# One transformer layer on eight cores: second norm's modulation by feature quarter, a wider weight ring, smaller last units

### What is the reference?

```python
cond = silu(c)
sh1, sc1, g1, sh2, sc2, g2 = split(cond @ ada_w + ada_b, 6)      # ada_w 2048 x 12288
h = rmsnorm(x, ln1_g) * (1.0 + sc1) + sh1
o = swa_sink_mixer(h, w_qkv, ...)                                # w_qkv 2048 x 3072
x = x + g1 * (o @ w_o)                                           # w_o 2048 x 2048
h = rmsnorm(x, ln2_g) * (1.0 + sc2) + sh2
x = x + g2 * (square(relu(h @ mlp_w1)) @ mlp_w2)                 # 2048 x 8192, 8192 x 2048
```

### What does the change do?

- The ada groups are paired anew: G1 by two quarters, then SC2 and SH2 of one feature quarter in one group. The `w_o` units stand in one run without ada units between them.
- After `w_o` come the groups of quarters 1 to 3 of the second norm, and between them units of four blocks of `w1`, one feature quarter at a time, each block in its own PSUM bank. The hidden blocks are transposed in banks 6 and 7.
- The norm's scale and its transpose are one matmul with a diagonal matrix; ScalarE modulates straight from PSUM, where GpSimd did.
- The ring has eight slots and is filled by transfers of two units, 16 KB to a partition; `stream` holds all full units in order. 
- The last units are three halves and two quarters, of which the first two need the last but one hidden block; the output is gated and stored in three parts.
- The last ada group (G2) is spread over hidden blocks 0, 1, 2, 3, 5, 7, 9 and 11.

```diff
-RING = 6
+RING = 8
+PAIR = 2
 SPLIT_HI, SPLIT_LO = 3, 2
 
 
 SH1, SC1, G1, SH2, SC2, G2 = range(6)
-ADA = ([((SH1, q), (SC1, q)) for q in range(DB)] + [((G1, q), (SC2, q)) for q in range(DB)]
-       + [((SH2, q), (SH2, q + 1)) for q in range(0, DB, 2)] + [((G2, q), (G2, q + 1)) for q in range(0, OB, 2)])
+ADA = ([((SH1, q), (SC1, q)) for q in range(DB)] + [((G1, q), (G1, q + 1)) for q in range(0, DB, 2)]
+       + [((SC2, q), (SH2, q)) for q in range(DB)] + [((G2, q), (G2, q + 1)) for q in range(0, OB, 2)])
 NADA = len(ADA)
-LATE = (1, 2, 3, 4, 5, 6)
-A_G1, A_SH2, A_G2 = DB, 2 * DB, 2 * DB + DB // 2
+A_G1, A_NORM2 = DB, DB + DB // 2
+A_G2 = A_NORM2 + DB
...
+LAST, HALF = FB - 1, UK // 2
+TAIL = ((LAST - 1, 0, HALF, 1), (LAST - 1, HALF, UK, 1), (LAST, 0, HALF, 1), (LAST, HALF, HALF + 1, 1), (LAST, HALF + 1, UK, 1))
+OUT = ((0, UW), (UW, UW + UW // 2), (UW + UW // 2, OWN))
+assert OB == 2
...
+EARLY = 4
+GATE_AFTER = (0, 1, 2, 3, 5, 7, 9, 11)
...
-    a = [u for g in range(A_G1, A_G2) for u in ada(g)]
+    a = [u for g in range(A_G1, A_NORM2 + 1) for u in ada(g)]
     queries = [("qkv", cb, kq) for cb in range(QB + 2, QKV_BLOCKS) for kq in range(KQ)]
     for w in start(3) + queries[:KQ]:
         s += [w, a.pop(0)]
-    s += queries[KQ:] + [a.pop(0) for _ in range(2 * AU)]
-    for cb in range(DB):
-        for kq in range(KQ):
-            s += [a.pop(0), ("wo", cb, kq)]
-    late = iter(ada(A_G2))
-    for j in range(FB):
-        w = [("w1", j, kq) for kq in range(KQ)]
-        if j == 0:
-            s += a + w[:2] + [next(late)] + w[2:] + [next(late)]
-        else:
-            before = [s.pop()] if j == FB - 1 else []
-            s += w + before + [("w2", j - 1, ob) for ob in range(OB)]
-        if j in LATE:
-            s.append(next(late))
-    return s + [("end", ob, half) for ob in range(OB) for half in range(2)]
+    s += queries[KQ:] + a
+    s += [("wo", cb, kq) for cb in range(DB) for kq in range(KQ)]
+    for q in range(KQ - 1):
+        a, w = ada(A_NORM2 + 1 + q), [("w1", j, q) for j in range(EARLY)]
+        lead = 4 if q == 0 else 3
+        s += a[:lead] + w[:1] + a[lead:6] + w[1:2] + a[6:] + w[2:]
+    s += [("w1", j, KQ - 1) for j in range(EARLY)]
+    gate = ada(A_G2)
+    def w2(j):
+        return [("w2", j, ob) for ob in range(OB)] + ([gate.pop(0)] if j in GATE_AFTER else [])
+    for kq in range(KQ):
+        s += [("w1", EARLY, kq)] + w2(kq)
+    for j in range(EARLY + 1, LAST):
+        s += [("w1", j, kq) for kq in range(KQ)] + w2(j - 1)
+    before = s.pop()
+    s += [("w1", LAST, kq) for kq in range(KQ)] + [before, ("w2", LAST - 1, 0), ("w2", LAST, 0)]
+    assert not gate
+    return s + [("end", e, 0) for e in range(len(TAIL))]
...
+def w1_bank(j):
+    return j if j < EARLY else j % 2
...
-            for n, (kind, i, j) in enumerate(STREAM):
+            for n in range(0, FULL, PAIR):
                 if n >= RING:
-                    sp.wait_ge(unit_done, n - RING + 1)
-                if kind == "end":
-                    src = w2_d[FB - 1, i, :, UNIT // 2 * j:UNIT // 2 * (j + 1)]
-                else:
-                    src = source[kind][i, j]
-                sp.dma_start(raw_of(n), src).then_inc(raw_in[n % RING], 16)
-            for ob in range(OB):
-                sp.wait_ge(y_ok, ob + 1)
-                sp.dma_start(out[:, UW * ob:UW * (ob + 1)], y[:, ob, :]).then_inc(y_out, 16)
-            sp.wait_ge(y_out, 16 * OB)
+                    sp.wait_ge(unit_done, n - RING + PAIR)
+                slots = raw[:, n % RING:n % RING + PAIR, :]
+                sp.dma_start(flat(slots), stream_d[n // PAIR]).then_inc(raw_in[n % RING // PAIR], 16)
+            for n in range(FULL, len(STREAM)):
+                row, at = tail_at(n - FULL)
+                sp.wait_ge(unit_done, n - RING + 1)
+                sp.dma_start(raw_of(n), tail_d[row, :, at:at + UW * chunks(n)]).then_inc(tail_in[n - FULL], 16)
+            for o, (c0, c1) in enumerate(OUT[:-1]):
+                sp.wait_ge(y_ok, o + 1)
+                sp.dma_start(out[:, c0:c1], y[:, c0:c1]).then_inc(y_out, 16)
+            sp.wait_ge(y_out, 16 * len(OUT))
...
                 if kind == "w1":
                     pe.wait_ge(act2_ok, j + 1)
-                    if j == 0 and i >= 2:
-                        pe.wait_ge(relu_ok, i - 1)
-                    banks = (i % 2,)
+                    if j == 0 and i >= EARLY:
+                        pe.wait_ge(relu_ok, i - EARLY + 1 if i < EARLY + 2 else i - 1)
+                    banks = (w1_bank(i),)
                 if kind == "w2":
                     pe.wait_ge(hid_ok, i + 1)
                     sides, banks = [(hid_hi[:, i % 2, :, :], hid_lo[:, i % 2, :, :])], (4 + j,)
-                    first, last = i == 0, False
+                    first, last = i == 0, i == LAST
                 if kind == "end":
-                    pe.wait_ge(hid_ok, FB)
-                    part = slice(UK // 2 * j, UK // 2 * (j + 1))
-                    sides, banks = [(hid_hi[:, (FB - 1) % 2, part, :], hid_lo[:, (FB - 1) % 2, part, :])], (4 + i,)
-                    first, last = False, j == 1
+                    src, k0, k1, ob = TAIL[i]
+                    pe.wait_ge(hid_ok, src + 1)
+                    sides, banks = [(hid_hi[:, src % 2, k0:k1, :], hid_lo[:, src % 2, k0:k1, :])], (4 + ob,)
+                    first, last = False, src == LAST and k1 == UK
...
-            for g in range(A_G1 + 2, A_G2 - 1):
-                upto(ADA_END[g])
-                ada_sum(g)
+            upto(AT["wo", 0, 0])
+            ada_sum(A_NORM2)
             upto(WO_END)
-            for q in range(DB):
-                pe.wait_ge(x1n_ok, q + 1)
-                transposes(q, x1n[:, q, :]).then_inc(x1t_mm, 1)
-            upto(AT["w1", 0, 0] + 1)
-            ada_sum(A_G2 - 1)
+            def turn_x1(q):
+                if q:
+                    pe.wait_ge(full2_ok, q)
+                for i in range(UK):
+                    mm = pe.matmul(ps[:, 6, P * i:P * (i + 1)], x1[:, UW * q + P * i:UW * q + P * (i + 1)], diag_2[:, :],
+                                   start=True, stop=True)
+                mm.then_inc(x1t_mm, 1)
+            pe.wait_ge(diag_2_ok, 1)
+            turn_x1(0)
+            for q in range(1, KQ):
+                upto(ADA_END[A_NORM2 + q] + 2)
+                ada_sum(A_NORM2 + q)
+                turn_x1(q)
...
-            act.wait_ge(x1_rs_ok, 1)
-            for q in range(DB):
-                act.activation(x1n[:, q, :], x1[:, UW * q:UW * (q + 1)], ACT.Copy, scale=x1_stat[:, 2:3]).then_inc(x1n_ok, 1)
-            for q in range(DB):
+            for cb in range(DB):
+                upto(min(AT["wo", cb, KQ - 1] + 4, WO_END))
+                square_x1(cb)
+            def modulate_2(q):
                 act.wait_ge(x1t_mm, q + 1)
-                act.copy(xt[:, UK * q:UK * (q + 1), 0:TOK], ps[:, q, :].rearrange("p (k n) -> p k n", k=UK)).then_inc(
-                    x1t_ok, 1)
-            def high_part_2(q):
+                act.wait_ge(cols_taken, cols_before(A_NORM2 + q + 1))
+                for i in range(UK):
+                    k, sh = UK * q + i, KC * COL_SEC[SH2] + UK * q + i
+                    ins = act.activation(xt[:, k, 0:TOK], ps[:, 6, P * i:P * (i + 1)], ACT.Identity, scale=scale[:, 1, k:k + 1],
+                                         bias=mod[:, sh:sh + 1])
+                ins.then_inc(full2_ok, 1)
                 act.wait_ge(full2_ok, q + 1)
                 act.copy(act_hi[:, UK * q:UK * (q + 1), 0:TOK], xt[:, UK * q:UK * (q + 1), 0:TOK]).then_inc(act2_hi_ok, 1)
 
-            high_part_2(0)
-            high_part_2(1)
-            upto(AT["w1", 0, 2] + 1)
-            high_part_2(2)
-            high_part_2(3)
+            modulate_2(0)
+            for q in range(1, KQ):
+                upto(ADA_END[A_NORM2 + q] + 3)
+                modulate_2(q)
...
+            upto(WO_END + 1)
+            dve.wait_ge(x1_rs_ok, 1)
+            dve.tensor_scalar(diag_2[:, :], ident[:, :], x1_stat[:, 2:3], None, ALU.mult).then_inc(diag_2_ok, 1)
 
             def low_norm_2(q):
                 dve.wait_ge(act2_hi_ok, q + 1)
@@ -857,32 +912,40 @@
                 dve.tensor_tensor(act_lo[:, part, 0:TOK], xt[:, part, 0:TOK], act_hi[:, part, 0:TOK].bitcast(F32),
                                   ALU.subtract).then_inc(act2_ok, 1)
 
-            upto(MLP_AT)
+            upto(WO_END + 2)
             low_norm_2(0)
-            low_norm_2(1)
-            upto(AT["w1", 0, 1] + 1)
-            take_cols(A_G2 - 1)
-            upto(AT["w1", 0, 2] + 1)
-            low_norm_2(2)
-            low_norm_2(3)
+            for q in range(1, KQ):
+                upto(ADA_END[A_NORM2 + q] + 3)
+                take_cols(A_NORM2 + q)
+                upto(ADA_END[A_NORM2 + q] + 4)
+                low_norm_2(q)
...
+            def gate_2(o):
+                c0, c1 = OUT[o]
+                if o:
```

(183 more changed lines are left out.)

42 lines of the change are left out of this document (24 added, 18 removed).

### Where does the old version spend its time?

One profiled execution on the slowest core, in us unless ns is written; L12 is line 12 of the kernel. 1 busy time (PEld: TensorE's weight loads), 2 busy tenths in 40 slices (PEclk: granted clock), 3 DMA queues, 4 the chain that ended last, 5 costly groups with the idle time before them and its releaser, 6 DMA issues.

```text
span 721.6 us, 6729 instructions; the slowest of 8 cores (715.9 to 721.6 us)
## 1 busy us (share of the span) xinstructions
PE 591.6 (82%) x2532; PEld 460.0 (64%) x2532; DVE 558.0 (77%) x425; ACT 329.3 (46%) x330; POOL 52.3 (7%) x49
## 2 busy tenths in 40 slices
PE   4499999898677759677663789998898999999997
PEld 4388878686455537445452667665677677777775
DVE  2885877877759997877878679877777778777777
ACT  3013131145453313333314266666556677777774
POOL 0020212050101000000006300000000000000000
PEclk9557777889999756897965899999998999999999
DMA  8999999999999999999999899999999999999993
GB/s 276 340 344 339 338 331 341 334 342 339 328 339 334 342 338 341 343 338 346 343 338 341 272 296 317 344 344 343 340 331 337 340 344 340 327 346 340 342 344 122
DMA packets 33260, 237.52 MB, mean 329 GB/s; under 512 B 3878, under 2 KB 3910, under 8 KB 4684
## 3 DMA queue, kind: packets, MB, share of 16 engines
q1 hardware_dynamic: 32976, 235.48, 96.4%
q10 hardware_dynamic: 252, 1.61, 0.8%
HBM read 236.56 MB, written 0.52 MB: 329 GB/s over the span
## 4 chain that ended last, share of the span: by engine, by line
DMA 39%; PE 24%; DVE 17%; issue 8%; ACT 8%; POOL 3%; POOLq 0%; SPq 0%; ACTq 0%; DVEq 0%
DMA raw<-in_w 18%; DMA raw<-in_wo 9%; DVE w_lo L677 9%; ACT w_hi L504 7%; DMA raw<-in_ada 6%; PE ps L326 6%; PE ps L332 6%; PE ps L327 6%; DMA raw<-in_qkv 5%; DVE acc L696 5%; PE ps L354 3%; POOL xt L907 2%; PE ps L401 2%; PE ps L413 1%; DVE acc L690 1%
## 5 line engine op out<-in xcount | busy, mean ns | idle before, releaser
L677 DVE TENSOR_TENSOR w_lo<-raw,w_hi 128x2048 fp32r<-128x2048 f32 (+1 forms) x138 | 309.9, 2259 | 121.8 <-ACT w_hi L504 107.4
L504 ACT CAST w_hi<-raw 128x2048 fp32r<-128x2048 f32 (+1 forms) x138 | 257.6, 1882 | 234.3 <-DMA raw<-in_qkv 113.6
L326 PE MATMUL ps<-w_hi,act_hi 128*128 128x512 f32 x448 | 195.0, 435 | 58.5 <-ACT w_hi L504 51.6
L696 DVE SCALAR_TENSOR_TENSOR acc<-raw,cond,acc 128x1024 f32<-128x1024 f32 x154 | 189.6, 1281 | 6.6 <-DMA raw<-in_ada 5.3
L327 PE MATMUL ps<-w_hi,act_lo 128*128 128x512 f32 x448 | 191.0, 426 | 0.0
L326 PEld LDWEIGHTS ps<-w_hi,act_hi 128*128 128x128 f32 x448 | 93.6, 209 | 90.2 <-issue 62.0
L332 PE MATMUL ps<-w_lo,act_hi 128*128 128x512 f32 x448 | 130.9, 420 | 6.4 <-DVE w_lo L677 6.0
L332 PEld LDWEIGHTS ps<-w_lo,act_hi 128*128 128x128 f32 x448 | 88.9, 203 | 36.0 <-DVE w_lo L677 17.5
L327 PEld LDWEIGHTS ps<-w_hi,act_lo 128*128 128x128 f32 x448 | 94.0, 210 | 19.9
L326 PE MATMUL ps<-w_hi,hid_hi 128*128 128x512 f32 x128 | 51.5, 403 | 1.3 <-ACT w_hi L504 1.0
L327 PE MATMUL ps<-w_hi,hid_lo 128*128 128x512 f32 x128 | 50.3, 393 | 0.0
(11 more groups left out here) (95 smaller groups left out, 271.7 us busy)
## 6 DMA issues: line engine op xcount, KB each, us to landing
raw<-in_w SPq DMA_DIRECT2D x94, 1024.0 KB, 13.7
raw<-in_ada SPq DMA_DIRECT2D x88, 1024.0 KB, 13.9
raw<-in_qkv SPq DMA_DIRECT2D x24, 1024.0 KB, 14.1
raw<-in_wo SPq DMA_DIRECT2D x16, 1024.0 KB, 14.2
raw<-in_w SPq DMA_DIRECT2D x4, 512.0 KB, 9.9
xt<-in_xt ACTq DMA_DIRECT2D x1, 1536.0 KB, 9.5
out_y<-y SPq DMA_DIRECT2D x2, 256.0 KB, 2.0
cols<-in_cols SPq DMA_DIRECT2D x1, 61.5 KB, 6.4
```

The lines of the kernel that those rows point to most:

```text
L326: pe.matmul(ps[:, bank, :], hi[:, k, :], w_hi[:, w % SPLIT_HI, k, :], start=first and k == 0, stop=False)
L504: act.copy(flat(w_hi[:, w % SPLIT_HI, 0:chunks(m), :]), raw_of(m)).then_inc(hi_ok, 1)
L677: dve.tensor_tensor(flat(w_lo[:, w % SPLIT_LO, part, :]), raw_of(n), flat(w_hi[:, w % SPLIT_HI, part, :]).bitcast(F32), ALU.subtract).then ...
L696: ins = dve.scalar_tensor_tensor(dst, src[:, e, :], c, dst, ALU.mult, ALU.add)
```

### How fast was the old version?

| | before |
|---|---|
| time, median of 3 | 725.7 us (723.73 to 731.59) |
| profiled execution, slowest core's span | 721.6 us (cores 715.9 to 721.6) |
| DMA | 237.52 MB, mean 329 GB/s over the span |
| PE busy | 591.6 us (82%) |
| DVE busy | 558.0 us (77%) |
| ACT busy | 329.3 us (46%) |
| POOL busy | 52.3 us (7%) |
| mean granted TensorE clock, slowest core | 0.854 |

### What happened to the run time?

The kernel now needs 1.2% more time.

| | after |
|---|---|
| time, median of 4 | 731.2 us (729.81 to 733.35) |
| before, beside it, median of 4 | 724.7 us (718.56 to 731.59) |
| ratio | 1.0125, interval 1.0089 to 1.0160 |
| profiled execution, its own time | 733.35 us |
| slowest core's span | 731.5 us (cores 721.2 to 731.5) |

What follows compares the result with a forecast made beforehand. The prediction took the weight stream as the bound, with TensorE nearly as full. From 725.7 us it took 6 us behind the second norm and 5.5 at the end, giving 714.2 us, range 707 to 722.

Steps and rivals of the forecast that it cites:

- the hole in the stream behind the second norm: After the second norm the stream falls 4.4 and 2.2 us short of 342 GB/s; 6 of these 6.6 us won.
- 7.5 us behind the last byte: At the end, a quarter as last unit and most output finished before it leave 7.5 us, not 13; 5.5 won.
- longer rows: In the weight transfers, longer rows change no byte and the DMA share is already full, so they gain nothing.
- landing in pairs: In the weight ring, pairs delay a unit by up to one unit's time, 3.07 us, but eight slots cover it.
- The way to the other side: From dense `w_o` and waiting w1 quarters on, TensorE never catches up, pairs worsen it: 8 us more, 734 us; slower 0.03.

### Why was the prediction wrong?

**The main cause.** The change lost its time behind the last weight byte. In both kernels this byte landed at 708.4 us (mean of the cores), and 17.9 us followed it where 9.9 had; this 8.0 us is practically the whole growth of the mean span from 718.2 to 726.3 us. The last unit of the program now waits 10.0 us between its landing and ScalarE's split, where it had waited 1.1. Two things in the change lengthen the end. First, the units of the last gate are spread up to hidden block 11. TensorE stands idle for 1.8 to 3.4 us behind the last of them, then makes the gate's sum (4.2 us) 53 us before the end in place of 161, and the wait for the split grows from 0.0 us at w1 block 13 to 8.2 at block 15 (1.8 of it behind the other unit of its pair). With those units moved back to blocks 0 to 7 the end was 13.6 us instead of 16.8 to 17.9. Secondly, a pair of slots is handed over only when both units have landed, and with one unit for each transfer the end was 13.3 us. The two overlap: with both undone, and the norm's last group closed first as well, it was 12.1. That the last byte did not land earlier, in spite of a faster flow, is the work of a hole in the middle of the stream: 150 to 160 MB took 35.1 us for 29.4.

**The prediction took 6 of the 6.6 us of the hole in the stream behind the second norm as won.** Wrong. The hole moved from just behind the norm to the point where the last feature quarter is needed, and cost 6.4 us on the profiled core. There TensorE closes the ada group only behind one w1 unit at the lower clock level, and the first unit of the quarter starts 17 us after the ada data are there. With the group closed first, the stretch from 150 to 160 MB fell from 34 or 35 us to 31.2. The prediction priced GpSimd's share (the modulation of 11.04 us was indeed taken out) but did not follow the new chain from the last ada unit through TensorE, VectorE and ScalarE to the first w1 unit.

**It estimated 7.5 us behind the last byte in place of 13, 5.5 won.** Wrong, and the largest miss: it was 17.9. Part of it is the starting point. The 13 us came from spreading the mean rate of 700 to 710 us; the transfer records of that core have the last byte at 711.0, 10.7 us before its end, and the mean of the cores is 9.9. The rest is that the last small unit was costed as if the engines stood ready when it landed. Before the change they nearly did, with a wait of 1.1 us; in the changed kernel the quarter unit waited 10.0 us, and its split ended 13.0 us after the landing, where that of the last half unit had ended after 4.2. From there to the end of the core it took 4.5 us for 5.3. So the smaller last units and the output in three parts together gained about 1 us.

**It gave longer rows nothing.** On one chip 10 MB in clean flow took 29.0 us in the changed kernel against 29.5, but the two kernels differ in more than the rows. On the chips where kernels that differ in the transfers alone or in little else ran side by side, 16 KB rows took 29.5 us against 29.7 with 8 KB rows, and 29.4 and 29.6 against 29.8. So the term was small rather than nothing: 0.2 to 0.4 us in 10 MB, an estimate of 5 to 9 us over 230 MB, and two kernels with the same rows differ by 0.2 themselves. Late in the MLP the changed kernel's slowest core loaded at 346 GB/s with a DMA share of 1.00, where it had been 342 with 0.99. The Trainium skill, HBM Reference, Specifications (TRN2), puts a core's share at some 358 GB/s when both cores of a pair load; the 342 and 346 GB/s here lie below that and agree.

**It gave landing in pairs no price, since eight slots cover it.** Wrong. With one unit for each transfer, and slower flow, the ratio to the kernel before was 1.0034 and not 1.0113 to 1.0125, some 6 us. The engines got each pair later, and 3.5 us of this stood at the end, where no slot covers it. With the two reorderings in place (gate units early, norm's last group closed first) one unit for each transfer no longer changed the time (ratio 1.0007 for 1.0009, 733.4 us for 734.1).

**The way to the other side that it named, at 734 us,** was that TensorE comes out of the middle behind its work, has no slack and never catches up, and that paired landings make it worse. Its time was near the 731.2 measured, its mechanism was half right. The pairs did cost time. But TensorE did catch up: between 650 and 663 us it stood idle on all eight cores for want of split weights. It fell behind after that, by the gate's late sum. That the number came out near is in part luck. What the prediction missed is that in a kernel whose TensorE is busy for 58.91 of 60 us near the end, work for it that is moved there is not made up again.

**What the loss was worth in time.** On one chip the kernel before took 732.5 us, the changed one 740.3, ratio 1.0113 (1.0047 to 1.0180), and the changed one with just the two reorderings 734.1, ratio 1.0009 (0.9984 to 1.0035). These two orders of work thus account for 6.3 of the 7.8 us lost there. The earlier gate units alone left the ratio at 1.0114 (1.0052 to 1.0177), the group closed first alone at 1.0046 (1.0020 to 1.0072). Not separated are the depth of eight slots and the new cut of the last units; with one unit for each transfer on top of the two reorderings 12.1 us still stand behind the last byte, 2.2 more than before the change.

### What carries over to other kernels?

In a streamed kernel, read two moments: when the last byte lands and when the span ends. What lies between is the backlog of the engines plus the last unit; how long the last unit waits between its landing and its first use tells the two apart (1.1 and 10.0 us here). A deeper ring may carry more backlog to the end, which no run here shows. Where the compute engine has almost no slack against the stream, extra work for it belongs early, and a reordering is costed along the whole chain of the item needed next, not by the engine that it relieves.

### What did the runs show of the hardware that was not expected?

- Rows of 16 KB in transfers of 2 MB against 8 KB in transfers of 1 MB, both with a DMA share of about 1.00 and eight cores loading: 29.5 against 29.7 us for 10 MB on one chip, 29.4 and 29.6 against 29.8 on another. The share of busy time does not show this.
- The kernel before took 724.7 us on one chip and 732.2 and 732.5 on two others, 1% apart, about as much as the change itself. Only ratios from one chip compare.
- The granted clock in the sparse middle of the changed kernel was 0.62 to 0.72 of full (20 us stretches, 340 to 420 us). With the norm's last group closed first, its sum of sixteen one-column matmuls fell into a stretch at 0.50 (430 to 435 us), the lower level of 1.2 GHz, after TensorE had stood idle for 4.83 us, and took 3.58 us. In the changed kernel it took 1.91 us in a stretch at 0.75, behind a w1 unit. The price of such small sums moves with the clock around them.
